# Products three units behind their transposes, in two attention passes over cached keys

### What is the reference?

```python
# even layer ("fox"): 8 samples, 4096 cached keys each, 8 heads of 64
s = einsum('bqhd,bkhd->bhqk', q, k) * scale + cum_q - cum_k   # forgetting bias, causal mask
y = einsum('bhqk,bkhd->bqhd', softmax(s), v)

# odd layer ("dilated"): 8 samples, a window of 2048 cached keys, 16 heads of 64
stats = [gather_attend(q, k_all, v_all, d, w // d) for w, d in ((128, 1), (512, 4), (2048, 16))]
y = mix_by_softmax_denominators(stats)
```

### Which lines change?

`products` run three slots behind `turn` instead of two, and everything that is counted from them (`half`, the maxima, `less`, `exponent`, `part_sum`, the new tokens' scores) moves one slot on with them. `VLAG` grows by one as well, so that `values` and the normalisation move by the same slot. The slots of the transposes, casts and low parts, and those of the side work, stay. The number of banks and buffers stays.

```diff
         SUM_EVERY = (nu - 6) // NP
-        LAG = 2
-        VLAG = nu + LEAD
+        LAG = 3
+        VLAG = nu + LEAD + 1
         turned = [bank[i] for i in (0, 1, 6)]
```

### What does the profiler show before the change?

One profiled execution on the slowest core, in us unless ns is written; L12 is line 12 of the kernel. 1 busy time (PEld: TensorE's weight loads), 2 busy tenths in 40 slices (PEclk: granted clock), 3 DMA queues, 4 the chain that ended last, 5 costly groups with the idle time before them and its releaser, 6 DMA issues. The chain is left out here.

```text
span 2582.5 us, 63592 instructions
## 1 busy us (share of the span) xinstructions
PE 2247.1 (87%) x26373; PEld 1750.9 (68%) x26373; DVE 1419.9 (55%) x2303; ACT 875.5 (34%) x1619; POOL 381.6 (15%) x512
## 2 busy tenths in 40 slices
PE   6798899899769987699999889997777776999998
PEld 3565777778548845577777667655676664777776
DVE  2436777777665456745422364476766656553333
ACT  2326444444322212333322221165333323332222
POOL 2003133333100000011100000033322310111000
PEclk8899999999969978899999999998877888999999
DMA  7413899999650043133233234444999921332321
GB/s 243 115 51 105 282 328 347 327 351 355 227 150 4 4 149 108 40 90 89 82 91 90 81 90 140 138 131 128 277 295 284 286 66 41 90 89 82 90 85 60
DMA packets 309258, 392.64 MB, mean 152 GB/s; under 512 B 26272, under 2 KB 227306, under 8 KB 308996
## 3 DMA queue, kind: packets, MB, share of 16 engines
q1 hardware_dynamic: 278036, 282.62, 35.7%
q0 software_dynamic: 30960, 106.25, 12.6%
HBM read 378.11 MB, written 10.70 MB: 151 GB/s over the span
## 5 line engine op out<-in xcount | busy, mean ns | idle before, releaser
L850 PE MATMUL bank<-yT,WH 128*128 128x288 f16 x3200 | 533.2, 290 | 45.8 <-DVE yT L704 34.6
L850 PEld LDWEIGHTS bank<-yT,WH 128*128 128x128 f16 x3200 | 314.6, 99 | 145.1 <-issue 48.8
L1410 DVE TENSOR_TENSOR KL<-bank,KH 128x512 f16<-128x512 f32 x416 | 280.0, 687 | 185.7 <-ACT KH L1388 151.5
L914 DVE SCALAR_TENSOR_TENSOR WL<-wring,WH 128x1024 f16<-128x1024 f32 x180 | 238.4, 1328 | 255.6 <-ACT WH L894 255.4
L1388 ACT CAST KH<-bank 128x512 f16<-128x512 f32 x416 | 239.4, 586 | 376.2 <-PE bank L1303 363.3
L850 PE MATMUL bank<-uT,WH 128*128 128x288 f16 x2048 | 338.0, 288 | 10.6 <-DVE WL L914 10.6
L850 PE MATMUL bank<-yT,WL 128*128 128x288 f16 x1600 | 332.3, 290 | 0.0
L894 ACT ACTIVATE WH<-wring 128x1024 f16<-128x1024 f32 x180 | 188.9, 1054 | 251.8 <-PE bank L850 221.1
L850 PEld LDWEIGHTS bank<-uT,WH 128*128 128x128 f16 x2048 | 201.6, 99 | 63.3 <-DVE WL L914 11.2
L850 PE MATMUL bank<-uT,WL 128*128 128x288 f16 x1024 | 210.9, 288 | 0.0
L850 PEld LDWEIGHTS bank<-yT,WL 128*128 128x128 f16 x1600 | 158.7, 99 | 42.0
(11 more groups left out here) (472 smaller groups left out, 4172.1 us busy)
## 6 DMA issues: line engine op xcount, KB each, us to landing
wring<-in_ada_w SPq DMA_DIRECT2D x96, 512.0 KB
vTd<-in_state_dil_k SPq DMA_DIRECT2D x160, 256.0 KB, 9.1
vslot<-in_state_dil_v POOLq DMA_DIRECT2D x156, 256.0 KB, 8.8
yT<-in_cache_fox_k SPq DMA_DIRECT2D x128, 256.0 KB
krows<-in_cache_fox_k SPq DMA_DIRECT2D x128, 256.0 KB
wring<-in_mlp_up SPq DMA_DIRECT2D x64, 512.0 KB
wring<-in_mlp_down SPq DMA_DIRECT2D x64, 512.0 KB
wring<-in_ev_w_in SPq DMA_DIRECT2D x26, 512.0 KB
```

Of the source, the lines that this page charges most:

```text
L850: last = nc.tensor.matmul(bank[b + h][:, 0:HALF], w[s % 2][:, c, :], x[:, s % parts * KC + c, h * HALF:(h + 1) * HALF], start=(s % parts = ...
L914: nc.vector.scalar_tensor_tensor(WL[s % 2][:, :, :], w[:, :, :], WSCALE, WH[s % 2][:, :, :], ALU.mult, ALU.subtract).then_inc(w_free, 1)
L1410: nc.vector.tensor_tensor(KL[i][:, :], turned[n % NT][:, :], KH[i][:, :], ALU.subtract).then_inc(lo_out, 1)
```

### How fast was the old version?

| what | us |
|---|---|
| median of 3 runs (2583.64 to 2588.15) | 2587.0 |
| the profiled execution | 2584.29 |
| its span | 2582.5 |
| PE busy in the span | 2247.1 (87%) |
| DVE busy | 1419.9 (55%) |
| ACT busy | 875.5 (34%) |
| first fox product to the last one's wait | 253.30 to 657.5 |
| first dilated transpose to the last | 1777.90 to 2057.2 |

### Did it help?

New time over old: 1.0046, so close to no change.

The changed kernel takes 2600.2 us (median of 20 runs; before 2588.2, also of 20), a ratio of 1.0046 with a 95% interval of 1.0027 to 1.0064: slower by 12 us, in the range and 5 us above the forecast.

What follows compares the result with a forecast made beforehand. The prediction took PE to bound the fox pass and transfers the dilated pass. Its terms, -13 + 7 + 5 + 6.5 + 3 + 0.5 = +9 us, gave 2593.3 on the profile's terms; it forecast 2595 us, range 2580 to 2608.

Steps and rivals of the forecast that it cites:

- Low parts: Fox pass, products waiting for their unit's low part: these waits should all but vanish, 13 us gained, bounds 7 and 15.1.
- the 25 waits: Fox pass before the change: products wait 15.1 us for low parts, read as following a cast 0.96 us late.
- The sign that I set for the banks: Transposes waiting for KL at L1303 would show that the transposes' banks make PE wait.
- that rival's 2601: Banks make PE wait, so only 7.5 us gained, 2601 us; chance 0.16, shared with full growth at the adds.
- what stands ahead of them: 7: Fox pass: DVE work moved into the adds' slot delays the adds, 7 us lost, bounds 0 and 12.7.
- the late cast: 5: Six even blocks after the first: the late cast falls on ACT's results slot, 5 us lost, bounds 0 and 5.8.
- values in odd blocks: 6.5: Fox pass: values now stand ahead of the first transposes, lengthening waits at the adds, 6.5 us lost, bounds 0 and 8.
- my sign "from 15 to about 35": Fox pass: PE's waits for p, the tile the adds write, rise from 15 to about 35 us.
- The clock: 3: PE's granted clock: two more drops expected if waits at the adds double, 3 us lost, bounds 0 and 7.
- The dilated pass: 0.5: Dilated pass: one more unit's products behind its last transposes, 0.5 us lost, bounds -2.4 and 3.

Runs made afterwards that it cites:

- second pair: Fox-pass profiles of two kernels: the change in the fox pass alone (418.2 us, ratio 1.0040) and in the dilated pass alone (408.2 us, 0.9997).
- first pair: Fox-pass profiles of the kernel before (404.5 us) and the whole change (419.9 us).
- half the keys: The whole change, with the second page of key tiles from the fox pass's fifth on loaded in 128 of 1024 columns only: 1.0024 against the kernel before.
- the run with the side work later: The whole change with every piece of side work one slot later (FIRST 7 for 6): 0.9985 against the kernel before.
- the adds put first: The whole change with DVE's side work issued right behind its slot's low part, ahead of half, maximum, less and partial sum: 1.0018 against the kernel before.
- the values alone: The kernel before with the fox pass's values one slot later, products keeping the lag of two: 1.0039 against the kernel before.
- the kernel before, with its old lag and the new phase of all of it: The kernel before with every piece of side work one slot earlier (FIRST 5 for 6), lag 2: 1.0038 against the kernel before.

### Why was the prediction right, and which of its terms were not?

For the pass, 404.5 to 419.9 us in the profiles, +15.4 (+10.0 in the second pair); my terms for it gave +8.5. The terms below are measured in the first pair.

- *Low parts: 13 gained; by the trace's names 11.8* (15.1 to 3.3)*, by the low parts' own ends about 8.* Transposes whose wait the trace names for a low part start 0.15 us behind the low part's end. So do those of seven more waits, six called "issue" (2.5 us) and the 1.31 in block 11 that is put down to keys. In block 4, kernel after, the low part of 396.89 ends 0.68 later, at 397.57:

```profile
394.48 0.59 ACT L1388 CAST KH<-bank 128x512 f16<-128x512 f32 x1 [1.45 <-PE bank L1303]
...
395.19 1.14 DVE L1450 TENSOR_REDUCE psm<-ST 128x64 f32<-128x576 f32 x1
396.36 0.61 DVE L1456 TENSOR_REDUCE csum<-psm 128x64 f32<-128x256 f32 x1
396.89 1.28 DVE L1410 TENSOR_TENSOR KL<-bank,KH 128x512 f16<-128x512 f32 x2
...
397.72 0.63 PE L1303 MATMUL bank<-cst,krows 128*128 128x128 f32 x4 [0.69 <-issue]
...
614.76 0.63 PE L1303 MATMUL bank<-cst,krows 128*128 128x128 f32 x4 [1.31 <-DMA krows<-in_cache_fox_k]
```

  With half the keys the same two waits have another name, as have three more of the seven:

```profile
399.08 0.63 PE L1303 MATMUL bank<-cst,krows 128*128 128x128 f32 x4 [0.69 <-DVE KL L1410]
...
612.63 0.63 PE L1303 MATMUL bank<-cst,krows 128*128 128x128 f32 x4 [1.41 <-DVE KL L1410]
```

  So of 15.0 us in the pass before, 7.1 (12 waits) stand at the transposes now.

  My reading of the 25 waits covered only some of them. Before, 14 (8.3 us) had a late cast with the low part right behind it; these are gone but for parts of three, as predicted. In nine (5.4 us) the cast was on time, and VectorE came to the low part 1.2 to 3.3 us behind it, from a maximum, sums or the new tokens' part. The change moves this work by a slot and leaves it ahead of a low part, as in the rows above, where the cast ended at 395.07 and the low part began at 396.89. I counted that work at the adds alone.

  The sign that I set for the banks, transposes that wait for low parts, has therefore come, and the measured 2600 lies next to that rival's 2601; but it is VectorE that ends these waits late, and the waits with a late cast did not move. Whether a fourth bank for the transposes would hide the rest no run tried.

  The late cast is now the third behind the values, as expected; in block 2 it starts 0.97 us behind its transposes (335.47 + 0.64 to 337.08), with ACT idle:

```profile
335.47 0.64 PE L1303 MATMUL bank<-cst,yT 128*128 128x128 f32 x4
...
337.08 0.59 ACT L1388 CAST KH<-bank 128x512 f16<-128x512 f32 x1 [1.87 <-PE bank L1303]
```

  What I did not see either: these waits seem to have covered for the adds, by the run with the side work later.
- *Adds, what stands ahead of them: 7, and the late cast: 5. Measured 6.0 in the even blocks together* (12.9 to 18.9). The first was right in mechanism and size: the adds put first took all of it back. The second was wrong: with the values alone one slot later the cast in the results' slot is late as well, by 0.9 us in four of the six blocks and by 1.7 in a fifth, and the even blocks' waits didn't change.
- *Adds, values in odd blocks: 6.5. Measured 8.2*: 3.1 at the adds and 5.1 for keys ahead of the transposes of the same slot, which half the keys showed to be the same loss under another name. But the values alone brought 3.5 of it at the adds, 5.2 at most; the rest came with the other moved work, since the kernel before, with its old lag and the new phase of all of it, waits for 10.8 us in the odd blocks, against 3.4. Together the adds lost 14.2 us against my 18.5; in the waits for p alone 9, so that my sign "from 15 to about 35" failed at 25, in part because I looked at one line of PE where the loss stands at two.
- *The clock: 3. Measured 10.3* (PE busy 364.4 to 374.6 for the same work; 6.1 in the second pair). This is the step that failed. I counted two more drops, behind the longest waits that I knew. In the profile, drops stand behind nine of the ten longest waits, those for keys of 1.8 to 2.2 us among them. By the mean clocks PE was at its lower level for about 2 x 0.06 x 420 = 50 us against 2 x 0.02 x 404 = 16, so I should have priced every wait of some 2 us by the row of such a drop, not only the longest. The Trainium skill (TensorE: Matmul & The Clock Gate, "HAM oscillation — how this bites in real kernels") tells of a loop whose recurring wait is paid for again by the clock each time; the 0.94 of this pass agrees, though the wait of 2.46 us had no drop behind it.
- *The dilated pass: 0.5; measured nothing* that the timing can tell from none (0.9997).

Three terms missed by 4 to 7 us each: the low parts gained 5 less, the adds lost 4 less and the clock cost 7 more than I said. They balanced in part: that the forecast is only 5 us low is partly luck. The sign came out for the reason given, the place of the adds, but the larger share of the loss is time in which PE works slowly, not time in which it waits. What stays open: why the waits for keys outside the slots of the adds differ from run to run, and the cause of the late cast, which was not tried.

### What carries over to other kernels?

When side work is counted in fixed slots, moving the main work by one slot moves every coincidence between them: lay out the slots of both on the engine that hands over, before counting what the move removes. Check a wait that the trace puts down to "issue" against the ends of what it could have waited for. Price a wait on TensorE with the slow work behind it as well as with itself. Where a wait can't be removed, harmless work in it may pay (it did where the clock fell behind the waits, and left the pass before as it was), and it is a cheap test of whether the clock is what is lost.

### What did the runs show of the hardware?

Nineteen microseconds of transposes that nobody needs made a pass shorter by 13.4 in its profile, with the clock up from 0.94 to 0.98. And the length of a wait alone didn't decide whether the clock fell: it was at 0.50 behind a wait of 1.79 us, and at 1.00 behind one of 2.46.
